# A fused recurrent and convolutional block: other places for block roots, tiles and transfers, a third bank, and two jobs moved to VectorE

**Profiler page.** One profiled execution on the slowest core, in us unless ns is written; L12 is line 12 of the kernel. 1 busy time (PEld: TensorE's weight loads), 2 busy tenths in 40 slices (PEclk: granted clock), 3 DMA queues, 4 the chain that ended last, 5 costly groups with the idle time before them and its releaser, 6 DMA issues.

```text
span 1971.2 us, 30042 instructions; the slowest of 8 cores (1957.9 to 1971.2 us)
## 1 busy us (share of the span) xinstructions
PE 1869.1 (95%) x11524; PEld 1135.8 (58%) x11598; DVE 1056.0 (54%) x1167; ACT 762.9 (39%) x841; POOL 109.8 (6%) x178
## 2 busy tenths in 40 slices
PE   0898899999989999999999999999999999999996
PEld 0554455555556666666666656556565665656564
DVE  5768697888661111112555463654536546355556
ACT  5778597778880101101213313122131321313244
POOL 0001000000000000000000000000000000000025
PEclk9999899999999999999999999999999999999998
DMA  9966834235435333445483334434354342544404
GB/s 269 264 188 142 179 108 107 44 57 97 83 66 126 74 65 65 91 81 93 115 149 66 67 73 81 81 65 86 60 91 85 66 86 46 105 71 80 76 11 171
DMA packets 40172, 193.62 MB, mean 98 GB/s; under 512 B 3936, under 2 KB 16480, under 8 KB 20832
## 3 DMA queue, kind: packets, MB, share of 16 engines
q0 software_dynamic: 18432, 132.65, 38.0%
q1 hardware_dynamic: 21600, 59.05, 9.4%
HBM read 315.94 MB, written 8.39 MB: 165 GB/s over the span
## 4 chain that ended last, share of the span: by engine, by line
PE 84%; DMA 5%; ACT 4%; issue 3%; DVE 3%; SPq 1%; POOL 0%; DVEq 0%; ACTq 0%; POOLq 0%
PE ps L672 30%; PE ps L415 16%; PE ps L692 13%; PE ps L494 7%; PE ps L458 6%; PE ps L625 6%; DMA xt<-xw 4%; PE ps L720 2%; DMA xm<-xmT 1%; PE ps L514 1%; DMA slab<-w_inp 1%; PE ps L532 1%; SPq L1479 1%; ACT xt L754 0%; DVE h2T L1317 0%
## 5 line engine op out<-in xcount | busy, mean ns | idle before, releaser
L672 PE MATMUL ps<-h2T,slab 128*128 128x342 bf16 x4128 | 600.6, 307 | 0.0
L672 PEld LDWEIGHTS ps<-h2T,slab 128*128 128x128 bf16 x4128 | 399.9, 97 | 200.5 <-issue 2.9
L692 PE MATMUL ps<-gated,slab 128*128 128x512 bf16 x1125 | 247.2, 379 | 1.4
L458 PE MATMUL ps<-hT,slab 128*128 128x342 bf16 (+1 forms) x1456 | 230.1, 314 | 9.2 <-ACT gg L813 4.3
L1380 DVE TENSOR_TENSOR xr<-ps,xr 128x1024 f32<-128x1024 f32 x144 | 172.2, 1220 | 98.1 <-PE ps L692 97.8
L415 PE MATMUL ps<-hT,slab 128*128 128x342 bf16 x1488 | 223.2, 308 | 0.0
L1348 DVE SCALAR_TENSOR_TENSOR acv<-upv,par_s,acv 128x1024 f32<-128x1024 f32 x88 | 112.8, 1281 | 195.0 <-ACT acv L1002 194.9
L458 PEld LDWEIGHTS ps<-hT,slab 128*128 128x128 bf16 x1456 | 143.7, 99 | 93.7 <-issue 13.8
L692 PEld LDWEIGHTS ps<-gated,slab 128*128 128x128 bf16 x1152 | 112.7, 98 | 134.7
L415 PEld LDWEIGHTS ps<-hT,slab 128*128 128x128 bf16 x1488 | 144.8, 97 | 73.4
L1348 DVE SCALAR_TENSOR_TENSOR acg<-upg,par_s,acg 128x1024 f32<-128x1024 f32 x88 | 112.7, 1281 | 116.6 <-ACT acg L1002 116.5
(11 more groups left out here) (141 smaller groups left out, 1830.0 us busy)
## 6 DMA issues: line engine op xcount, KB each, us to landing
slab<-w_up POOLq DMA_DIRECT2D x44, 1024.0 KB, 8.3
slab<-w_inp POOLq DMA_DIRECT2D x36, 1024.0 KB, 10.8
slab<-w_dn POOLq DMA_DIRECT2D x22, 1024.0 KB, 9.4
xt<-xw SPq DMA_DIRECT2D x16, 1024.0 KB, 7.3
xm<-xmT SPq DMA_DIRECT2D x16, 514.0 KB, 15.0
xs<-xmT SPq DMA_DIRECT2D x48, 171.0 KB, 6.2
xf<-xpT SPq DMA_DIRECT2D x16, 512.0 KB, 18.0
wst<-w_lx SPq DMA_DIRECT2D x8, 1024.0 KB, 13.9
```

The source lines that it names most:

```text
L458: last = pe.matmul(ps[:, bk, 0:c1 - c0], lhsT=wv[:, k, w0:w0 + 128], rhs=hT[:, k, c0:c1], start=(k == 0), stop=(k == KC - 1))
L672: last = pe.matmul(ps[:, 3 * wi + g, 0:GW], lhsT=wv[:, k, wi * 128:wi * 128 + 128], rhs=h2T[:, g, k, :], start=(k == 0), stop=(k == KC - 1))
L692: last = pe.matmul(ps[:, d0 + nb, :], lhsT=wd[cl // 2][:, cl % 2, m * 128:(m + 1) * 128], rhs=gated[H % 2][:, cl, nb * 512:(nb + 1) * 512] ...
```

**Old kernel.**

| | us |
|---|---|
| runs of the kernel before | 1975.22, 2226.51 and 2255.52 |
| the profiled execution's own time | 1972.86 |
| its span on the slowest core (core 2) | 1971.2 |
| spans of the eight cores | 1957.9 to 1971.2 |
| TensorE busy | 1869.1 (95%) |
| VectorE busy | 1056.0 (54%) |
| ScalarE busy | 762.9 (39%) |
| GpSimd busy | 109.8 (6%) |

**Reference program.**

```
h = rmsnorm(x, g_mix);  p = h @ w_in           # x: (2, 4096, 2048) float32, w_in: 2048 x 9216
lru_x, lru_gate, sc_b, sc_c, sc_v, gate_lru, gate_sc = split(p)
xc = causal_dwconv(lru_x, 4 taps) + bias       # branch A, 1024 channels
r, i = sigmoid(xc @ Wa + ba), sigmoid(xc @ Wx + bx)        # 16 diagonal blocks of 64
a = exp(-8 * softplus(-lam) * r);  u = sqrt(1 - a*a) * (i * xc)
y[t] = a[t] * y[t-1] + u[t]
y_lru = (gelu(lru_gate) * y) @ lru_w_out
y_sc = (sc_b * causal_dwconv(sc_c * sc_v, 3 taps)) @ sc_w_out      # branch B
merged = sigmoid(gate_lru) * y_lru + sigmoid(gate_sc) * y_sc
x = x + merged @ w_o
u = causal_dwconv(rmsnorm(x, g_ffn) @ ffn_w_up, 3 taps)            # 2 x 5632 channels
x = x + (silu(u_gate) * u_val) @ ffn_w_down
out = rmsnorm(x, g_final)
```

**Patch.**

- ScalarE squares the tile that completes a window after the unit's square root and its pieces, not ahead of the root; VectorE's reciprocal and the two `rs` pieces move into the unit behind, the `rs` pieces to the end of their place. The second piece of that place moves from units 5 and 13 to 6 and 14.
- The first window's root comes ahead of the squares of tile 8.
- Two transfers of the third window's `xT` are put behind `lx` 10 and 11 instead of 7.
- From piece `lg 6,1` on, the pieces go through three banks.
- From unit 26 on, `lx_copy` and `xc_start` are done by VectorE.
- The first merged gate's sigmoid is written as a tanh (0.5 + 0.5 tanh(x / 2)), ahead of the pieces of the last unit.
- In the last block of the final norm TensorE sums one more tile of squares, and GpSimd one less.

```diff
--- before.py
+++ after.py
@@ -59,7 +59,7 @@
     pre = [[rest.pop(0) for _ in range(7)], [rest.pop(0) for _ in range(5)], [rest.pop(0) for _ in range(3)]]
     plan = [[[], [], []] for _ in range(NU)]
     for i in range(24):
-        for _ in range(2 if i in (5, 13) else 1):
+        for _ in range(2 if i in (6, 14) else 1):
             plan[i][0].append(rest.pop(0))
         if i < 22:
             plan[i][1].append(rest.pop(0))
@@ -67,8 +67,7 @@
             plan[i][1].append(rest.pop(0))
     assert not rest
     for w in (1, 2):
-        plan[8 * w - 2][0][0:0] = [("rs", w, 0)]
-        plan[8 * w - 2][0].append(("rs", w, 1))
+        plan[8 * w - 2][0] += [("rs", w, 0), ("rs", w, 1)]
     for c in range(8):
         plan[NPRE - 1 + c][2].append(("lg", c, 0))
         plan[NPRE + c][0].append(("lg", c, 1))
@@ -92,8 +91,15 @@
     return None
 
 
+THREE = PIECE_NO[("lg", 6, 1)]
+
+
 def piece_bank(p):
-    return 6 + PIECE_NO[p] % 2
+
+    n = PIECE_NO[p]
+    if n < THREE:
+        return 6 + n % 2
+    return (3, 6 + THREE % 2, 7 - THREE % 2)[(n - THREE) % 3]
 
 
 def evac_count(p):
@@ -194,7 +200,7 @@
 SLOT_BEFORE = [max([i for i in range(j) if SLOT[i] == SLOT[j]], default=None) for j in range(len(SLABS))]
 
 
-XT_AT = {4: ("lx", 3), 5: ("lx", 3), 6: ("lx", 6), 7: ("lx", 6), 8: ("lx", 7), 9: ("lx", 7), 10: ("lx", 14), 11: ("lx", 14)}
+XT_AT = {4: ("lx", 3), 5: ("lx", 3), 6: ("lx", 6), 7: ("lx", 6), 8: ("lx", 10), 9: ("lx", 11), 10: ("lx", 14), 11: ("lx", 14)}
 XT_BEFORE = {}
 for m_, at_ in XT_AT.items():
     j_ = min(j for j in range(2, len(SLABS)) if SLOT_BEFORE[j] is not None and SLAB_LAST[SLABS[SLOT_BEFORE[j]]] > RESULT_NO[at_])
@@ -434,8 +440,10 @@
             def piece(p):
 
                 n, bk = PIECE_NO[p], piece_bank(p)
-                if n >= 2:
-                    name, cnt = evac_count(PIECES[n - 2])
+                if n == THREE:
+                    pe.wait_ge(lx_copied, 8)
+                elif n >= 2:
+                    name, cnt = evac_count(PIECES[n - (3 if n > THREE else 2)])
                     pe.wait_ge(evac[name], cnt)
                 if p[0] == "rs":
                     pe.wait_ge(wrs_done, p[1])
@@ -582,6 +590,7 @@
                     wait_slab(("oc", j // 2))
                     if n == 0:
                         pe.wait_ge(z_done, 24)
+                        pe.wait_ge(gg_out, 23)
                     elif br == 1:
                         pe.wait_ge(tm_done, j + 1)
                         if j == 0:
@@ -697,12 +706,16 @@
             def fin_sum(tb):
 
                 w = FBLK[tb][1]
-                pe.wait_ge(facc_done, (KC - 2) * (tb + 1))
+                pe.wait_ge(facc_done, (KC - 2) * (tb + 1) - (1 if tb == TB - 1 else 0))
                 if tb == 0:
                     pe.wait_ge(fin_added, 8)
                 elif tb >= 2:
                     pe.wait_ge(fin_done, KC * (tb - 1))
                 pe.matmul(ps[:, 6 + tb % 2, 0:w], lhsT=onesf[:, :], rhs=facc[tb % 2][:, 0:w], start=True, stop=False)
+                if tb == TB - 1:
+                    pe.wait_ge(fsq_done, KC * (tb + 1) - 1)
+                    pe.matmul(ps[:, 6 + tb % 2, 0:w], lhsT=onesf[:, :], rhs=fsq[(KC * tb + KC - 2) % 4][:, 0:w],
+                              start=False, stop=False)
                 pe.wait_ge(fsq_done, KC * (tb + 1))
                 pe.matmul(ps[:, 6 + tb % 2, 0:w], lhsT=onesf[:, :], rhs=fsq[(KC * tb + KC - 1) % 4][:, 0:w],
                           start=False, stop=True).then_inc(result, 1)
@@ -823,7 +836,8 @@
                 if i < NPRE:
                     act.wait_ge(lx_scaled, i + 1)
                 else:
-                    lx_copy(i)
+                    if i < NPRE + 2:
+                        lx_copy(i)
                     act.wait_ge(lx_copied, i - NPRE + 1)
                 if i >= 2:
                     act.wait_ge(ix_done, i - 1)
@@ -885,9 +899,9 @@
                 chunk_squares(k)
                 if k == 14:
                     sc_acc(1)
-            tile_squares(8)
             first_rms()
             xc_start(0)
+            tile_squares(8)
             scale_weights(2)
             read_piece(PRE[2][1])
             scale_weights(3)
@@ -916,29 +930,29 @@
                     sc_acc(acc_place(i, 0))
                 if i < NPRE:
                     decay(i)
+                if i == NU - 1:
+
+                    act.wait_ge(result, RESULT_NO[("ig", 0, 0)])
+                    act.activation(out=v3(sgl0[:, :]), in_=ps3(0), func=AF.Tanh, scale=0.5).then_inc(sig_done, 1)
                 for p in PLAN[i][0]:
                     read_piece(p)
                 gate_tanh(i, 1)
                 if acc_place(i, 1) is not None:
                     sc_acc(acc_place(i, 1))
-                if i == NU - 1:
-                    act.wait_ge(result, RESULT_NO[("ig", 0, 0)])
-                    act.activation(out=v3(sgl0[:, :]), in_=ps3(0), func=AF.Sigmoid).then_inc(sig_done, 1)
                 if i >= NPRE:
                     decay(i)
-                if i in (5, 13):
-                    tile_squares(10 + i)
                 act.wait_ge(a2_done, i + 1)
                 act.activation(out=rr[:, :], in_=rr[:, :], func=AF.Sqrt, scale=-1.0,
                                bias=1.0).then_inc(root_done, 1)
-                if i in (5, 13):
-                    window_rms((i + 3) // 8)
                 if acc_place(i, 2) is not None:
                     sc_acc(acc_place(i, 2))
-                if 1 <= i < NU - 2:
+                if 1 <= i < NPRE:
                     xc_start(i + 2)
                 for p in PLAN[i][1]:
                     read_piece(p)
+                if i in (5, 13):
+                    tile_squares(10 + i)
+                    window_rms((i + 3) // 8)
                 if i + 1 < NPRE:
 
                     act.activation(out=sm[:, 121:122], in_=sm[:, 72:73], func=AF.Tanh)
@@ -1099,6 +1113,23 @@
                 if i >= 8:
                     dve.wait_ge(lh_out, i - 7)
                 dve.tensor_copy(out=ab[t][:, 0:3], in_=lh[:, c, :]).then_inc(lh_in, 1)
+
+            def lx_copy(i):
+
+                dve.wait_ge(result, RESULT_NO[("lx", i)])
+                dve.wait_ge(scan_done, i - 2)
+                dve.wait_ge(lx_copied, i - NPRE)
+                dve.tensor_copy(out=v2(ab[i % 3][:, 3:1027]), in_=ps[:, lx_bank(i):lx_bank(i) + 2, :]).then_inc(lx_copied, 1)
+
+            def xc_start(i):
+
+                c = i % 8
+                dve.wait_ge(lx_copied, i - NPRE + 1)
+                dve.wait_ge(ix_done, i - 1)
+                dve.wait_ge(xcb_done, i - 1)
+                dve.wait_ge(xc_init, i)
+                dve.tensor_scalar(out=xc[i % 2][:, :], in0=ab[i % 3][:, 3:1027], scalar1=colp(P_CW4 + c * 4 + 3),
+                                  scalar2=colp(P_CB + c), op0=ALU.mult, op1=ALU.add).then_inc(xc_init, 1)
 
             def halo_out(i):
                 dve.wait_ge(lx_scaled, i + 1)
@@ -1224,6 +1255,8 @@
                 q = i % 2
                 if i >= 1:
                     scan(i - 1)
+                if i in (6, 14):
+                    window_recip((i + 2) // 8)
                 if i == 1:
                     lx_scale(2)
                     keep_state(0)
@@ -1262,23 +1295,24 @@
                         conv_tap(i + 1, 2)
                         narrow(i + 1)
                     input_gate(i)
+                    if i < NU - 2:
+                        lx_copy(i + 2)
+                        xc_start(i + 2)
                     if i == NU - 1:
                         dve.wait_ge(result, RESULT_NO[("op", 0, 0)])
                         dve.wait_ge(sig_done, 1)
-                        dve.tensor_tensor(out=v3(tm0[:, :]), in0=ps3(3), in1=v3(sgl0[:, :]), op=ALU.mult).then_inc(tm_done, 1)
+                        dve.scalar_tensor_tensor(out=v3(tm0[:, :]), in0=v3(sgl0[:, :]), scalar=1.0, in1=ps3(3),
+                                                 op0=ALU.add, op1=ALU.mult).then_inc(tm_done, 1)
                 dve.wait_ge(ix_done, i + 1)
                 dve.wait_ge(root_done, i + 1)
                 dve.scalar_tensor_tensor(out=ii[q][:, :], in0=ii[q][:, :], scalar=0.5, in1=rr[:, :],
                                          op0=ALU.mult, op1=ALU.mult).then_inc(u_done, 1)
-                if i in (5, 13):
-                    window_recip((i + 3) // 8)
             scan(NU - 1)
             keep_state(NU - 1)
 
             for s in range(2):
                 dve.memset(sacc[s][:, GW:384], 0.0).then_inc(const_done, 1)
             for j in range(16):
-                tm = tm0 if j == 0 else tm1
                 for br in range(1 if j == 0 else 0, 2):
                     dve.wait_ge(result, RESULT_NO[("op", j, br)])
                     dve.wait_ge(sig_done, 2 * j + br + 1)
@@ -1288,8 +1322,13 @@
                         dve.tensor_tensor(out=v3(sgl[:, :]), in0=ps3(3), in1=v3(sgl[:, :]), op=ALU.mult).then_inc(pm_done, 1)
                         dve.wait_ge(pm_done, j + 1)
```

(11 more changed lines are left out.)

**Outcome.** Change in run time: -0.56%.

The changed kernel takes 0.9944 of the time of the kernel before, with a 95% interval of 0.9917 to 0.9972: about 11 us off 1974 us (5.5 to 16 by the interval), where 20 had been forecast. The profiled execution took 1970.18 us, the longest of the nine runs that are left (1959.01 to 1970.18, median 1964.32); its slowest core, core 3, took 1968.6 us.

What follows compares the result with a forecast made beforehand. TensorE was taken to bound the kernel. The terms summed as 10.5 + 6 + 6.5 + 0.4 - 3 = 20 us off 1975 us, giving 1955 us, range 1944 to 1966.

Steps and rivals of the forecast that it cites:

- first window root: Units 5 and 6: root ahead of the late tile brings unit 6's second gate at about 219 instead of 229.6, 10.5 us gained.
- second: Second window's root: its wait of 3.9 us of the same origin goes; with the clock behind it, 6 us gained.
- last units: Last units: gate-piece waits of 4.3 us go and the last block's 2.5 us wait falls to near nothing; 6.5 us together.
- final sum: Last block of the final norm: TensorE summing one more tile of squares gives 0.4 us.
- 3 us for tile 8: Start: squaring tile 8 after the first root delays tile 9's load and with it the first gate; 3 us lost.
- the strongest way to slower: Roots and six units: tiles slip more, waits only change name, VectorE's 2.4 us per unit lands on the path; 1982 us.
- VectorE's added work: Six units: the added 2.4 us in each might land on the path, part of the slower case of 1982 us.

**Why the prediction was wrong.**

The forecast was 1955 us, as a gain of 23 us (first window root 10.5, second 6, last units 6.5, final sum 0.4) less 3 us for tile 8. The direction was right; the gain measured was 11 us, 0.9944 of the kernel before.

**Main cause.** The change earns about 20 us and gives nearly half of it back in two of its own places. With the second piece put back in units 5 and 13 and the squares of tile 8 put back ahead of the first root, and all else as changed, the kernel took 1955.06 us, 0.9896 of the kernel before (interval 0.9879 to 0.9913). The piece is the larger of the two: putting tile 8 back alone left the ratio at 0.9947, so the piece makes the 0.0051 between, 10 us. Put back alone, with tile 8 as changed, the piece gave 5 to 6 us in two runs (1958.45 and 1959.69 us).

**The step that failed** is the one at the first root: "With the root first, the tile behind it and the root's products behind two pieces, the second gate of unit 6 should come at about 219 instead of 229.6". It came at 230.6 us on the core that was read, and 230.3 in the median. A part of that lateness is tile 8's: the first gate of unit 5 already comes at 200.7 us instead of 193.0 (median of the cores). The step's own part is the stretch from there to the second gate of unit 6, which fell only from 33.2 to 27.9 us, 5.3 us of the 10.5. I counted the two pieces as cover for the late tile and did not ask who empties their banks. The first of them is multiplied, as it is read out, by the finished short convolution of its block, and the plan carries that convolution's accumulation along with the piece: from ahead of the tile to behind it. TensorE then waited 1.5 to 6.6 us for that product, by the core. With the piece put back the stretch took 22.2 us and the second gate came at 222.5 us, with tile 8 put back as well at 219.5 (medians). The 11.0 us of the stretch bear out the 10.5 of the forecast as what the root's new place can give; that 219.5 meets its 219 is luck, as the forecast was read on core 2, a late one (229.6 us before, the median 226.6). The accumulation is only a part: with it alone put ahead of the tile, the stretch from the first gate of unit 5 to the second of unit 6 fell from 27.9 to 25.0 us, and to 22.2 with the whole piece back. The other part goes with a wait for the next window's transfer of up to 4.0 us at the first root of the changed kernel, and up to 3.5 with the accumulation ahead of the tile; with the piece put back it is 0 to 1.6 us. How much of the other part that is, and how much the lower clock behind it, the runs do not separate.

**A mis-sized term** is the 3 us for tile 8. The mechanism was right (one buffer, so tile 9 is loaded only when tile 8 is squared), the size was not: the stretch from the first gate of unit 0 to that of unit 1 grew from 20.0 to 26.9 us. The sum had no price for the lower clock behind the wait: on core 3, 2.3 us of the loss is one piece that took 4.79 us instead of 2.5, at a granted clock of 0.50. Moved alone in the kernel before, tile 8 cost 0.30% (0.16 to 0.43), 6 us. It was on record as the strongest way to slower that the tiles might slip by more than I counted; they did, but not enough to turn the sign.

**A second mis-sized term** is the second root. The forecast of 6 us for the root in units 13 and 14 was read on core 2, where the stretch from the first gate of unit 13 to the second of unit 14 took 28.9 us (315.96 to 344.84); the median was 25.8. With the piece back it takes 22.2 us on nearly every core: 3.6 us in the median, 6.7 on the core read.

**What held.** The last units were forecast at 6.5 us and, with their part alone in the kernel before, gave 0.9968, 6.3 us: both waits on gate pieces are gone in the changed kernel, and VectorE's 2.03 us per unit lie in a wait that it had (3.64 us before, 1.37 after). The final sum gave 0.5 us (1393.4 to 1392.9 us from the last gate product to the end, the former with the last units' part alone). That VectorE's added work might land on the path did not come about. That the kernel with both places put back takes the 1955 us of the forecast is partly luck: the forecast had taken off 3 us for tile 8, which that kernel does not lose, so its gains were put at 23 us and came to 20.5.

**A term put at nothing, and what stays open.** The two moved transfers had no price in the sum. In the median of the cores the stretch from the second gate of unit 6 to the first of unit 13 grew from 86.6 to 88.0 us, on core 3 to 91.3. Core 2 there, first the kernel before, then the changed one:

```profile
250.09 1.89 ACT L754 ACTIVATE xt<-xt 128x2048 f32<-128x2048 f32 x1
```

```profile
234.65 1.07 POOL L1479 DMA_DIRECT2D xT<-xpT  x2
...
254.87 1.91 ACT L767 ACTIVATE xt<-xt 128x2048 f32<-128x2048 f32 x1 [3.47 <-DMA xt<-xw]
...
258.02 0.59 PE L522 MATMUL ps<-xcb,gwx_s 128*128 128x512 bf16 x2 [2.39 <-ACT rr L862]
```

The two transfers are now issued just ahead of this tile's load, which takes 15.2 us to land instead of 6.6; ScalarE waits for it, and TensorE for ScalarE. With tile 8 moved alone, where the tiles are late too but the transfers are in their old place, that load took 7.6 us (core 0), and the stretch stayed at 86.6 us. So the traces put this loss, a us or two, down to the moved transfers and not to the later tiles; the transfers were not run by themselves. With both places put back the kernel is 20.5 us faster with them moved, so they are not the main cause of the shortfall.

**What to carry to other kernels.**

When a late transfer is moved behind other work on an engine that runs in order, list everything that now stands behind it on that engine, also what a plan moves there by itself: the piece that was to cover the wait brought along an instruction that had to wait for it. Work that is moved to cover one wait has left another place bare, so look at what it covered there before. And where one buffer carries a row of loads, each issued when the one ahead is used up, a delay of the first passes on to the next: here the first was used up 6.6 us later, and the second landed 2.9 us after it was wanted.

**What the runs showed of the hardware.**

The same load took twice as long with other transfers in flight: on core 2 a tile landed 6.6 us after its issue in the kernel before and 15.2 us after it in the changed one, where two other transfers had been issued 4 to 5 us ahead of it.

Equal programs with equal loads do not run alike on the eight cores. With both places put back the spans of the profiled execution lie in two groups, 1942.6 to 1944.5 and 1951.9 to 1954.0 us. In each of the four runs of that kernel exactly one core of each pair (0 and 1, 2 and 3, 4 and 5, 6 and 7) is in the longer group, and which one it is changes from run to run. In the profile, from 100 to 360 us TensorE waits 7.1 to 8.8 us for gate tanhs and transfers on the cores of the longer group and 1.7 to 3.2 us on the others. The time of the kernel is that of the longer group, so a stall has to be read there.

The gains do not add up in the time of the slowest core. Putting tile 8 back gave nothing that can be measured (0.9947 against 0.9944), putting the piece back 5 to 6 us, and both 9 to 10; but the intervals of these ratios are 0.2 to 0.3% wide to each side, 4 to 6 us, so whether the two really support each other is not shown.
